# GpSimd in place of VectorE for the weights' sum in the chunks by seven products

### What is the reference?

```python
def sq_relu_mlp(h, w_up, w_down):
    return jnp.square(jax.nn.relu(h @ w_up)) @ w_down
...
x = x + sq_relu_mlp(rms_norm(x, norm_ffn_g[layer]), ffn_w_up[layer], ffn_w_down[layer])
```

### What was edited?

The sum `two` of every chunk, twelve in all, is made by a loop in GpSimd's program, in the same form, with the same waits for the transfer and for the low part of the chunk before. It counts on a semaphore of its own (`seven_two`), for which `high(1)` and `three` now wait; VectorE's semaphore counts two sums a chunk in place of three. `two` and its calls are gone from VectorE's program.

```diff
+        seven_two = x_in[2]
...
+            for n in range(QUAD * SEVEN_CHUNKS):
+                pool.wait_ge(seven_in[n % 2], IN0 + 32 * (n // 2 + 1))
+                if n:
+
+                    pool.wait_ge(seven_lo, seven_count(SEVEN * (n - 1) + 4))
+                w = seven_in_to[n % 2]
+                pool.tensor_tensor(seven_pair, w[:, 0:2 * T], w[:, T:3 * T], ALU.add).then_inc(seven_two, 1)
...
-                    elif o in (1, 2, 5):
-                        act.wait_ge(seven_add, ADD0 + 3 * n + {1: 1, 2: 2, 5: 3}[o])
+                    elif o == 1:
+                        act.wait_ge(seven_two, IN0 + n + 1)
+                    elif o in (2, 5):
+                        act.wait_ge(seven_add, ADD0 + 2 * n + (1 if o == 2 else 2))
...
-                def two(n):
-
-                    dve.wait_ge(seven_in[n % 2], IN0 + 32 * (n // 2 + 1))
-                    if n:
-
-                        dve.wait_ge(seven_lo, seven_count(SEVEN * (n - 1) + 4))
-                    w = seven_in_to[n % 2]
-                    dve.tensor_tensor(seven_pair, w[:, 0:2 * T], w[:, T:3 * T], ALU.add).then_inc(seven_add, 1)
-
                 def three(n):
 
-                    dve.wait_ge(seven_add, ADD0 + 3 * n + 1)
+                    dve.wait_ge(seven_two, IN0 + n + 1)
...
-                    dve.wait_ge(seven_add, ADD0 + 3 * n + 2)
+                    dve.wait_ge(seven_add, ADD0 + 2 * n + 1)
...
-                            two(QUAD * c)
                             low(SEVEN * QUAD * c)
...
-                        if i % SEVEN == 2 and i + 5 < end:
-                            two(at // SEVEN + 1)
```

### What does the profiler show before the change?

How to read it: one execution, slowest core, us unless ns; L and a number is a source line. 1 busy time by engine, 2 the same in 40 slices (tenths; PEclk the granted TensorE clock), 3 DMA queues, 4 the chain that set the end, 5 groups by cost and what they waited for, 6 DMA issues and landing times.

```text
span 1981.6 us, 28619 instructions
## 1 busy us (share of the span) xinstructions
PE 1969.6 (99%) x9972; PEld 1627.6 (82%) x9972; DVE 1246.8 (63%) x1922; ACT 853.6 (43%) x1339; POOL 32.9 (2%) x62
## 2 busy tenths in 40 slices
PE   9999999999999999999999999999999999999999
PEld 7777788888887888898989888778888888888888
DVE  6555546665656775696876569574444686563545
ACT  4555544232334554544444443474333544432333
POOL 0000000000000110000000000000000000000000
PEclk9999999999999999999999999999999999999999
DMA  4222234555542111323233312211222412223222
GB/s 158 86 85 85 75 106 172 200 191 191 197 145 88 50 59 65 107 96 106 86 106 128 108 44 105 76 60 69 96 96 95 151 46 85 96 95 105 88 99 91
DMA packets 60817, 207.32 MB, mean 105 GB/s; under 512 B 7080, under 2 KB 10152, under 8 KB 60736
## 3 DMA queue, kind: packets, MB, share of 16 engines
q1 hardware_dynamic: 56832, 193.49, 28.4%
q0 software_dynamic: 3184, 10.53, 2.0%
q10 hardware_dynamic: 720, 2.23, 0.3%
HBM read 204.09 MB, written 2.13 MB: 104 GB/s over the span
## 4 chain that ended last, share of the span: by engine, by line
PE 97%; DVE 2%; ACT 1%; issue 0%; DMA 0%; SPq 0%; ACTq 0%; DVEq 0%
PE bank L860 26%; PE bank L862 25%; PE bank L861 25%; PE bank L1302 2%; PE bank L1304 2%; PE bank L1303 2%; PE bank L983 1%; PE bank L1058 1%; PE bank L1042 1%; PE bank L965 1%; PE bank L968 1%; PE bank L916 1%; PE bank L1010 1%; PE bank L918 1%; PE bank L917 1%; PE bank L1446 0%
## 5 line engine op out<-in xcount | busy, mean ns | idle before, releaser
L860 PE MATMUL bank<-b_hi,w_hi 128*128 128x512 f32 x2252 | 886.8, 394 | 1.5 <-DVE w_lo L2759 0.6
L862 PE MATMUL bank<-b_hi,w_lo 128*128 128x512 f32 x2252 | 876.9, 389 | 0.0
L861 PE MATMUL bank<-b_lo,w_hi 128*128 128x512 f32 x2252 | 876.7, 389 | 0.0
L2759 DVE TENSOR_TENSOR w_lo<-w_raw,w_hi 128x1024 fp32r<-128x1024 f32 (+3 forms) x289 | 343.5, 1189 | 288.0 <-ACT w_hi L1789 287.7
L860 PEld LDWEIGHTS bank<-b_hi,w_hi 128*128 128x128 f32 x2252 | 422.8, 188 | 98.4 <-issue 8.5
L862 PEld LDWEIGHTS bank<-b_hi,w_lo 128*128 128x128 f32 x2252 | 422.7, 188 | 88.4
L861 PEld LDWEIGHTS bank<-b_lo,w_hi 128*128 128x128 f32 x2252 | 423.0, 188 | 87.5 <-issue 2.4
L1789 ACT ACTIVATE w_hi<-w_raw 128x1024 fp32r<-128x1024 f32 (+3 forms) x289 | 296.8, 1027 | 302.3 <-PE bank L862 274.6
L3917 DVE SCALAR_TENSOR_TENSOR arena<-bank,vec,arena 128x511 f32<-128x511 f32 x88 | 65.7, 749 | 85.9 <-ACT arena L2653 80.6
L2841 DVE TENSOR_TENSOR x<-bank,x 128x512 f32 (+1 forms) x56 | 38.6, 691 | 66.1 <-PE bank L862 57.9
L2653 ACT ACTIVATE arena<-bank,vec 128x512 f32<-128x512 f32 x44 | 30.2, 688 | 107.9 <-PE bank L862 105.7
(11 more groups left out here) (399 smaller groups left out, 2339.8 us busy)
## 6 DMA issues: line engine op xcount, KB each, us to landing
w_raw<-in_wstream SPq DMA_DIRECT2D x277, 512.0 KB, 3.3
arena<-in_ada SPq DMA_DIRECT2D x48, 512.0 KB, 3.3
plain<-in_wseven SPq DMA_DIRECT2D x12, 512.0 KB, 5.5
early<-in_wseven SPq DMA_DIRECT2D x12, 512.0 KB, 6.2
w_raw<-in_wstream SPq DMA_DIRECT2D x12, 384.0 KB, 3.0
arena<-crow POOLq DMA_DIRECT2D x16, 256.0 KB, 4.8
w_raw<-in_wstream SPq DMA_DIRECT2D x10, 256.0 KB, 2.6
x<-in_xT ACTq DMA_DIRECT2D x4, 512.0 KB, 6.9
```

The costliest lines, as they stand in the source:

```text
L860: nc.tensor.matmul(dst, whi, rhs_hi(k), start=(k == 0), stop=False)
L861: nc.tensor.matmul(dst, whi, rhs_lo(k), start=False, stop=False)
L862: last = nc.tensor.matmul(dst, wlo, rhs_hi(k), start=False, stop=(k == n - 1))
L2759: dve.tensor_tensor(lo, w_raw[slot][:, 0:width], hi.bitcast(F32), ALU.subtract).then_inc(w_lo_done, 1)
```

### How long did it take before?

| | before |
|---|---|
| median of 3 runs | 1985.02 us (1984.85 to 1985.1) |
| the profiled execution: own time, span | 1983.31 us, 1981.6 us |
| granted TensorE clock, mean | 1.00 |
| busy, whole span: TensorE (PE), VectorE (DVE), ScalarE (ACT), GpSimd (POOL) | 1969.6, 1246.8, 853.6, 32.9 us |
| busy in 856 to 894 us, the first group: PE, DVE, ACT, POOL | 37.19, 36.13, 18.63, 0.00 us |
| busy in 1027 to 1065 us, the third group: PE, DVE, ACT, POOL | 38.00, 34.35, 18.19, 0.00 us |

### What happened to the run time?

Change in run time: +0.23%.

| | before | after |
|---|---|---|
| median of 17 runs of each, taken in turn | 1983.73 us | 1988.46 us |
| ratio, 95% interval | | 1.0023, 1.0016 to 1.003 |
| profiled execution: own time, span | 1983.31, 1981.6 us | 1988.45, 1986.8 us |
| granted TensorE clock, mean | 1.00 | 1.00 |
| busy over the span: DVE, POOL | 1246.8, 32.9 us | 1252.9, 64.9 us |

The kernel is slower by 0.23%, some 4.7 us. VectorE's busy time has risen by 6.1 us although 12 x 1.22 = 14.6 us of sums were taken from it. Most runs of these kernels fall into two sets about 1.6 us apart, with a mean granted clock of 1.000 or of 0.999, and all profiles shown here but that of the nine added sums are of the first set.

A forecast was written before the change was run, and what follows sets the result against it. TensorE was taken to set the pace in the three groups, VectorE following closely. A likeliest cost of 3 us before 1 to 2 us gained gave 1986.5 us, range 1982 to 1993.

The forecast's parts named there:

- The likeliest case: Whole kernel: no measurable change, 1986.5 us, range 1982 to 1993; faster 0.05, same 0.67, slower 0.28.
- The gain: Groups of chunks by seven products: a VectorE relieved of twelve sums gives back 1 to 2 us.
- The bound of 3.6 us: TensorE's idle time ahead of triples, 2.0 us for a low part plus 1.6 for an addition, limits what can be regained.
- The stand at each sum: VectorE's two-SBUF-operand operations beside GpSimd's sum: VectorE stands still 2.1 us instead of the 1.14 saved; chance 0.6.
- the price of the stand in time: Nine sums inside the groups: at most about 4.5 us lost, likeliest 3 us before the 1 to 2 us gained.
- The lead: Inside the groups: a lead of three products takes up part of the at most 4.5 us loss.
- The mean: Per chunk in the groups: 10.4 us of VectorE work with the stand, against the 9.9 us a chunk lasts.
- The rival, lateness: GpSimd's sum before the third operand: about 2.5 us just fits into roughly 2.8 us; no chance given.

### Why the time came out as it did, and the prediction with it

**The main cause.** GpSimd's sum and VectorE's low part each read two SBUF operands, and the low part isn't finished while the sum runs. In nine places inside the groups a low part took 2.06 to 2.57 us in place of 0.68; that is 22.3 - 6.1 = 16.2 us of standing still, where the nine sums that VectorE no longer makes saved 9 x 1.14 = 10.3. These low parts used to be ready 0.9 to 1.5 us before TensorE needed them, less than the mean stand of 1.8 us, so TensorE waited at eight of the nine, 4.5 us in all. The groups lasted 123.3 us against 118.3 before, and the kernel took 1988.46 us against 1983.73. With GpSimd writing zeros for just as long, at the same places and with the same signals, no low part was drawn out, the groups lasted 115.7 us and the kernel took 1982.15 us, a little less than before (ratio 0.999). So the sum's running beside VectorE costs 123.3 - 115.7 = 7.6 us in the groups, and the lighter VectorE gives back 2.6.

The Trainium skill ("SBUF — State Buffer", "Who interferes with whom") says that a VectorE instruction with two SBUF inputs contends with a GpSimd instruction that reads SBUF, not with one that only writes it. The Trainium skill ("SBUF — State Buffer", "Summary: rules for kernel authors") says that of such a pair the second one to issue fully blocks until the first finishes. The traces agree on each point: low parts of 2.5 us beside sums, 0.68 us beside fills, additions with one SBUF operand unharmed at 0.41 us, and a GpSimd sum of 3.24 us for 2.41 where VectorE's operation had begun first. The fills take away GpSimd's adding together with its reading, so that it is the reading rests on the Trainium skill's sentence and not on a run of its own.

**The likeliest case.** The prediction took "no measurable change" as likeliest, at 1986.5 us with a range of 1982 to 1993. The time, 1988.46 us, lies in the range, and the direction was right. But the change can be measured: the interval of the ratio, 1.0016 to 1.003, leaves out 1. The mechanism that the prediction gave 0.6, VectorE standing still beside GpSimd's sum, decided it. That 1986.5 came within 2 us is in part luck: it was 1.5 us above a first median of 1985.02, and in the runs taken in turn the kernel before took 1983.73, so that 4.7 us were lost where 1.5 had been forecast.

**The gain.** "1 to 2 us back" was too small: with the blocking removed it was 2.6 us in the groups. The bound of 3.6 us counted two waits of TensorE twice, once at the weight load (2.0 us) and once at the matmul behind it (1.6 us): both entries stand at 865.8 us in the first group and at 950.7 in the second. That the gain lies under the bound doesn't confirm it; it is above the 2.0 us of real waits, since other products of these two groups were a few tenths of a microsecond slow too.

**The stand at each sum.** A stand of 2.1 us for each sum was forecast; 16.2 / 9 = 1.8 was measured. The duration of 2.5 us that was worked out for GpSimd's sum also held (2.41 undisturbed).

**The step that failed: the price of the stand in time.** The prediction weighed 10.4 us of VectorE work in a chunk, with the stand and without the sum, against the 9.9 us that a chunk lasts, put the loss at 4.5 us at most over nine chunks, let a lead of three products take up part of it, and came to 3 us before the gain of 1 to 2. Measured, the same cost is 7.6 us before the gain and 5.0 after it. Three things were wrong.

- The lead. Three products later in the order is not three products of time: the low part is begun only behind a finished product and was ready 0.9 to 1.5 us ahead of its own. The stands, 1.8 to 1.9 us in eight places and 1.4 in one, are longer, and in the eight the rest, 0.3 to 0.9 us, became a wait.
- The mean. The 9.9 us were right as TensorE's own pace: undisturbed, a product takes 1.42 us and seven take 10.0. But VectorE's work in the third group was 34.35 us busy in 38, about 9.0 us a chunk, not 9.4, and with the sum gone and the stand added about 9.7, still under TensorE's pace. By that sum this group loses nothing; it lost 1.2 us, of which 0.9 are TensorE's waits at two drawn-out low parts.
- The gain, counted twice. The 10.4 us already left out the sum that VectorE no longer makes, so the 1 to 2 us could not be taken off once more.

How little of a stand is absorbed was shown by adding nine such sums to the kernel before, into tiles that nobody reads: VectorE stood still for 17.0 us and the kernel took 1999.96 us, about 15 us more than before at a like granted clock.

**The rival, lateness.** That GpSimd's sum fits into the time between the fifth low part and the third operand was right: with fills of the same length nothing waited. ScalarE's three waits for GpSimd after (1.2 to 1.3 us) all stood behind a sum that VectorE had itself held up, 2.88 to 3.24 us in place of 2.41.

**Where it is harmless.** With GpSimd making the first sum of each group alone the time was that of before (1984.38 us, ratio 1.0001), although a low part of 1024 columns was drawn out to 2.98 us there: TensorE showed no wait at that place.

### What carries over to other kernels?

Before work moves from VectorE to GpSimd, list the VectorE operations that will run beside it. Here those with two SBUF operands stood still while GpSimd's sum ran, so a move that frees 1.14 us took 1.8. An addition that read a bank and one SBUF operand was not held up, fills by GpSimd held up nothing, and a stand cost nothing where TensorE did not need the result yet. Price a stand by how long before its use each held-up result used to be ready (here 0.9 to 1.5 us), and not by the mean of a stage.

### What did the runs show of the hardware?

The profile counts the standing still as busy time of VectorE: its busy total rose from 1246.8 to 1252.9 us with 14.6 us of work taken away, while with fills in place of sums it was 1234.8. No row of VectorE's waits names GpSimd for it; one sees it in the maximum of a group's durations and in the place of its end, 0.55 us behind GpSimd's. A GpSimd fill of 1024 columns took 0.95 us and a sum of as many 2.41.
